# Rope scores by two rounded products of stacked queries, modulation strips at the start, and a reordered tail, in a fused MLA, chunk-MLP and PEER layer

## The chip, the cores and the metric

The kernel runs on one core of a Trainium2 chip. The metric is the device time of one execution in microseconds; a kernel is timed several times and the median is given. The engines are TensorE (PE in the profile, with its weight loads as PEld), VectorE (DVE), ScalarE (ACT), GpSimd (POOL) and SyncE (SP), which mostly issues transfers.

## The reference

One layer is computed for 128 prompt tokens and 1024 sample tokens of width 1024. Cut to what matters:

```python
mod = silu(c) @ w_mod + b_mod            # six rows of 1024: shift1, scale1, gate1, shift2, scale2, gate2
h = x * (1 + scale1) + shift1
z = h @ w_in                             # 1024 -> 512 + 512 + 384 + 256 + 64
a_out = gelu(ua) * (w_s @ standardize(gelu(va)) + b_s)
q = rms_norm(q_lat) @ w_qb               # 4 heads, 128 columns without position, 64 with (rope)
ckv = rms_norm(kv_lat); k_rope = rope(k_rope)
s = q_nope @ k_nope.T + rope(q_rope) @ k_rope.T          # 128 cached keys + 1024 own ones
b_out = softmax(s * scale) @ v
x = LN1(alpha * x + gate1 * (concat(a_out, b_out) @ w_o))
h2 = x * (1 + scale2) + shift2
q = (h2 @ w_pq).reshape(T, 8, 2, 128)    # PEER: 8 heads, two halves
s = q . sub_keys                         # 128 sub-keys per half
i_top, s_top = top 16 of each half; the best 16 of the 256 sums; g = softmax of these
peer = sum_k g_k * gelu(u[id_k] . h2) * v[id_k]          # 16384 experts
y = LN2(alpha * x + gate2 * peer)
```

The outputs are y for prompt and samples, and ckv and k_rope of the prompt.

## The kernel before, in words

`build()` runs three blocks one after the other, each with a program per engine, and all engines meet between blocks: `mixer_inputs` (0 to 360 us), `middle` (360 to 1196 us) and `experts` (1196 to 3364 us). Tokens go in nine tiles of 128: tile 0 is the prompt, 1 to 8 the samples (`LAST` is 8).

**`mixer_inputs`.** SyncE issues all loads in one order: four chunks of w_mod (2 MB each, 1024 x 512), the tokens of two tiles, the cached keys, w_in in four pieces of columns (512, 512, 384, 320), then eight small weights, among them those of the latents and of the queries. TensorE first multiplies each chunk by silu(c) of two conditionings (L555); VectorE copies the two rows (L380), TensorE turns them into columns (L548, `columns`), and VectorE makes `modc` and `sp1` of them (L382, L384), which releases `mod_ready`. Then ScalarE modulates the tokens and `project(i)` multiplies them by the pieces of w_in (L491), for tile 0 each piece behind a wait for its load. Its third piece waits for `lat_ready` of the tile before. `project(0)` and `project(1)` stand ahead of `finish(0)`; VectorE's work for tile 0 waits for all small weights (`wl`). `finish(i)` (L500 to L535) makes queries, keys, values and the gated MLP, and transposes the rope part of the queries (L535), which ScalarE copies to `slots`. Once tile 0's latents are made, ScalarE stores them and waits for the store. GpSimd waits for `mod_ready`, clears halves of `krT` and a tile of zeroes, and writes 33.5 MB of zeroes with 48 transfers, four in flight (L286, L292), to the table of PEER gates `g_dram`; these go by another queue than SyncE's loads.

**`middle`.** Work goes in slots n = 4 i + h of tile i and head h, 36 with attention and eight more. In a slot, TensorE turns the probabilities of head h (`turned`, L970), multiplies the scores of the next head (`dots`: for each of three groups of 384 keys one product of the positionless part, L953, and one of the rope part, L956, both f32), and multiplies the values (L983); VectorE finds the maximum, ScalarE takes the exponential and normalises (L1162). In between stands the work of earlier tiles, in a fixed order per slot: `mix` (output projection), `turn` (L913: transposes of the tile after the first layer norm, which ScalarE modulates, L1097), `query` (L931: products with w_pq), `score` (L941), and on VectorE `residual_in`, `residual_out` (the layer norm's two halves), `lists` (top 16 of a head pair) and `decode`; ScalarE's `spread` (L1127) widens a list of indices and `root` (L1136) takes the layer norm's square root. Results of TensorE's side work share two banks in the order of the table `W`, which `number` fills, so each waits until the one two places ahead is read. The modulations 1 to 5 are multiplied in the first slots (`EARLY_MOD`) in four strips of 32 columns (L861) with a bias product each (L863). Slots 36 to 43 are the tail: lists of tiles 7 and 8, and then 32 units that route the last two tiles' gates by one-hot products.

**`experts`** multiplies all 16384 experts' rows densely, by f32 halves in a rounded format (fp32r), and is as it was.

Of the kernel before, what the change touches and what calls it, by code (L numbers as in the profile page):

```python
# [112 lines left out]
def build(nc, a):  # L113
# [11 lines left out]
    with es:  # L125
# [14 lines left out]
        with ExitStack() as mid:  # L140
            big = sb(mid, "big", [P, KT * H * P * 2])
            krT = sb(mid, "krT", [P, 2, KT * P])
# [14 lines left out]
def place(pool, slots, g_dram, placed, d, h, first=0, last=TOPK):  # L157
# [4 lines left out]
    for k in range(h * TOPK + first, h * TOPK + last):  # L162
# [4 lines left out]
            compute_op=ALU.add).then_inc(placed[d], 16)  # L167


def mixer_inputs(nc, a, sb, sem, PS, ident, modc, sp1, silu, slots, carry, work, big, krT, kT, vv, front, mod_in, g_dram):  # L170

    with ExitStack() as c:
# [24 lines left out]
        qr = sb(c, "qr", [P, H * ROPE])  # L197
# [11 lines left out]
        sel = sb(c, "sel_a", [3, 2])  # L209
# [3 lines left out]
        mrow = free[0:3, D:3 * D].rearrange("p (c d) -> p c d", c=NM)  # L213
# [5 lines left out]
        zero_set = sem("a_zset")  # L219
        cl, wl = sem("a_small"), sem("a_weights")  # L220
        kl, zl = sem("a_kv"), [sem(f"a_in{n}") for n in range(len(Z))]
        silu_ready, m_used, m_row, m_cols, m_made, mod_ready, sel_ready, id0, id1 = (sem(f"a_{n}") for n in (
            "silu", "mused", "mrow", "mcols", "mmade", "mod", "sel", "id0", "id1"))
# [5 lines left out]
        trl, tra, trq, qlT_ready, ao_ev, q_ev, k_ev, v_ev, qr_ready, qr_ev = (sem(f"a_{n}") for n in (  # L229
            "trl", "tra", "trq", "qlT", "ao", "qev", "kev", "vev", "qr", "qrev"))  # L230
# [4 lines left out]
        with nc.Block() as block:  # L235
            @block.sync
            def _(sp):
                sp.dma_start(cond[:, :, :], a["cond"]).then_inc(cl, 16)
                sp.dma_start(mrow[2:3, :, :], a["b_mod"]).then_inc(cl, 16)
# [13 lines left out]
                for half in range(2):  # L253
                    sp.dma_start(krT[half * ROPE:(half + 1) * ROPE, half, P:2 * P], a["ckrT"]).then_inc(wl, 16)
# [5 lines left out]
                sp.wait_ge(z_ready, NT * 4)  # L260
                sp.dma_start(pre[:, 0, :], a["w_mod2"][0, :, :]).then_inc(mod_in[0], 16)
# [7 lines left out]
            def _(pool):  # L269
                pool.memset(ident[:, :], 0.0).then_inc(id0, 1)  # L270
                pool.wait_ge(id0, 1)
                pool.affine_select(out=ident[:, :], in_=ident[:, :], compare_op=ALU.not_equal, fill=1.0,
                                   base=0, pattern=[[-1, P]], channel_multiplier=1).then_inc(id1, 1)
                pool.wait_ge(id1, 1)
# [19 lines left out]
                for k in range(4):  # L294
                    pool.wait_ge(zeroed[k], (NZ // 4 + P // TB) * 16)

# [10 lines left out]
            def dve_tile(dve, i, m):  # L307
# [39 lines left out]
                dve.tensor_copy(ckT[:, :, :], PS[7][:, 0:KK * P].rearrange("p (k t) -> p k t", k=KK))  # L347
                for half in range(2):
# [236 lines left out]
def middle(nc, a, sb, sem, PS, ident, modc, sp1, silu, slots, carry, work, first_in, big, krT, kT, vv, front, mod_in, x1_dram, gate_dram, g_dram, placed):  # L585
# [14 lines left out]
    for n in range(NSLOT):  # L600
# [13 lines left out]
        if h == 2:  # L614
            if 0 <= i - 2 < NT:
                number("score", i - 2, 2)
# [29 lines left out]
    with ExitStack() as c:  # L646
# [99 lines left out]
        with nc.Block() as block:  # L746
# [90 lines left out]
            def _(pe):  # L837
# [169 lines left out]
                for n in range(NSLOT):  # L1007
# [7 lines left out]
                    if n < NH:  # L1015
                        values(n)
# [1104 lines left out]
```

## Time and profile before

| | us |
|---|---|
| median of 3 runs | 3360.21 |
| fastest, slowest run | 3357.39, 3365.18 |
| the profiled execution | 3366.01 |
| its span | 3364.2 |
| `mixer_inputs` | 0 to 360.4 |
| `middle` | 360.4 to 1196.4 |
| `experts` | 1196.4 to 3364.2 |

The page gives 97% of the span as busy for TensorE, 77% for VectorE, 37% for ScalarE and 47% for GpSimd. The mean granted TensorE clock is 0.986 of full. A share over the whole span says little here, as each block has its own limits: TensorE is busy for 345.7 of the mixer's 360.4 us, for 780.5 of the middle block's 836.0 and for 2130.7 of the experts' 2167.8. The page's table of slices shows the transfers busy at nine tenths at the start (394 GB/s), then at a tenth or less while the mixer's later tiles are multiplied.

### The profile page before, as it was taken

To read this page: it belongs to the slowest core of one execution; us is meant where nothing else is said; L and a number is where in the kernel's file an instruction comes from. 1 tells how busy PE (TensorE), PEld (TensorE's weight loads), DVE (VectorE), ACT (ScalarE), POOL (GpSimd) and SP (SyncE) were. 2 spreads that over 40 slices of the span, in tenths; PEclk is the share of its full clock that TensorE was granted. 3 is DMA by queue.
4 is the path that set the end of the run, shared out by engine and by line. 5 is a ranking of instruction groups with operands and counts; after the bars stand their busy time and mean duration, and the time that the engine had idled before them with its cause. 6 is when DMAs were issued, how large, how long until landed. Compare 5 with 4: busy or idle time off the path is not lost.

```text
span 3364.2 us, 46369 instructions
## 1 busy us (share of the span) xinstructions
PE 3256.9 (97%) x17064; PEld 2748.8 (82%) x17064; DVE 2591.4 (77%) x5323; ACT 1238.0 (37%) x2289; POOL 1572.3 (47%) x969
## 2 busy tenths in 40 slices
PE   8999999999997979999999999999999999999996
PEld 3566467778877679989899999998999999999996
DVE  0232247887877979999999888899999998888865
ACT  1232333433332843333333333333333433333333
POOL 1100002688777058888888888432333332222201
PEclk9999899999998989999999999999999999999998
DMA  9600635666666599999999999998998999898943
GB/s 394 259 21 20 238 151 179 173 172 187 182 193 174 215 331 350 340 345 351 351 352 357 352 346 373 387 361 342 358 369 343 369 361 354 344 354 347 359 161 115
DMA packets 290763, 952.91 MB, mean 283 GB/s; under 512 B 92905, under 2 KB 146281, under 8 KB 231793
## 3 DMA queue, kind: packets, MB, share of 16 engines
q1 hardware_dynamic: 154322, 513.36, 41.4%
q0 software_dynamic: 135936, 436.53, 37.4%
q8 instruction: 132, 2.16, 0.3%
q14 instruction: 85, 0.70, 0.1%
q10 hardware_dynamic: 288, 0.16, 0.0%
HBM read 888.70 MB, written 61.24 MB: 282 GB/s over the span
## 4 chain that ended last, share of the span: by engine, by line
PE 54%; DVE 6%; DMA 3%; issue 1%; ACT 0%; SPq 0%; DVEq 0%; ACTq 0%
PE bank L1688 27%; PE bank L1702 27%; DMA work<-in_u 3%; DVE ring L1815 1%; DVE acc L1832 1%; DVE uL L2001 1%; DVE vL L1996 1%; DVE ga L2028 0%; DVE cL L1993 0%; ACT uR L1775 0%; DVE slots L1937 0%; DMA work<-x_scratch 0%; ACT vR L1767 0%; DVE st L1961 0%; DVE slots L1958 0%
## 5 line engine op out<-in xcount | busy, mean ns | idle before, releaser
L1649 POOL DMA_INDIRECT ring<-in_uv,slots x384 | 580.9, 1513 | 784.8 <-DVE carry L1832 676.7
L163 POOL DMA_INDIRECT g_cells<-slots x384 | 715.6, 1864 | 336.2 <-DVE slots L1414 218.0
L1688 PE MATMUL bank<-hR,uR 128*128 128x384 f32 x2048 | 688.7, 336 | 20.4 <-DVE uL L2001 20.3
L1688 PE MATMUL bank<-hR,uL 128*128 128x384 f32 x2048 | 688.1, 336 | 0.0
L1688 PE MATMUL bank<-hL,uR 128*128 128x384 f32 x2048 | 686.7, 335 | 0.0
L1761 ACT ACTIVATE cR<-ga 128x384 fp32r<-128x384 f32 x256 | 134.6, 526 | 947.4 <-PE bank L1702 670.7
L1702 PE MATMUL bank<-vR,cR 128*128 128x512 f32 x1536 | 477.5, 392 | 0.7 <-DVE slots L1937 0.7
L1702 PE MATMUL bank<-vR,cL 128*128 128x512 f32 x1536 | 476.0, 391 | 0.0
L1702 PE MATMUL bank<-vL,cR 128*128 128x512 f32 x1536 | 475.7, 391 | 0.0
L1815 DVE CUSTOM_DVE_ANT_0 ring<-ring,slots 128x1024 f32<-128x1024 f32 x384 | 467.8, 1255 | 3.9 <-DMA ring<-in_uv,slots 3.8
L1688 PEld LDWEIGHTS bank<-hR,uR 128*128 128x128 f32 x2048 | 385.2, 188 | 33.4 <-DVE uL L2001 23.7
L1688 PEld LDWEIGHTS bank<-hL,uR 128*128 128x128 f32 x2048 | 385.1, 188 | 9.4
L1688 PEld LDWEIGHTS bank<-hR,uL 128*128 128x128 f32 x2048 | 384.9, 188 | 0.0
L1702 PEld LDWEIGHTS bank<-vL,cR 128*128 128x128 f32 x1536 | 288.3, 188 | 64.5
L1702 PEld LDWEIGHTS bank<-vR,cL 128*128 128x128 f32 x1536 | 288.1, 188 | 62.8
L1996 DVE TENSOR_TENSOR vL<-work,vR 128x1024 fp32r<-128x1024 f32 x256 | 313.0, 1223 | 33.8 <-ACT vR L1767 33.3
L1832 DVE SCALAR_TENSOR_TENSOR carry<-ring,cs,carry 128x1024 f32<-128x1024 f32 x254 | 326.4, 1285 | 9.1
L2001 DVE TENSOR_TENSOR uL<-work,uR 128x1024 fp32r<-128x1024 f32 x256 | 311.8, 1218 | 19.4 <-ACT uR L1775 19.3
L1702 PEld LDWEIGHTS bank<-vR,cR 128*128 128x128 f32 x1536 | 284.7, 188 | 44.2 <-issue 0.9
L1775 ACT ACTIVATE uR<-work 128x1024 fp32r<-128x1024 f32 x256 | 267.7, 1046 | 18.0 <-DMA work<-in_u 17.6
L931 PE MATMUL bank<-slots,work 128*128 128x128 f32 x2304 | 263.9, 276 | 7.1 <-ACT slots L1097 6.2
L931 PEld LDWEIGHTS bank<-slots,work 128*128 128x128 f32 x2304 | 260.7, 193 | 10.0 <-issue 8.0
(305 smaller groups left out, 4093.8 us busy)
## 6 DMA issues: line engine op xcount, KB each, us to landing
work<-in_u SPq DMA_DIRECT2D x256, 512.0 KB, 6.2
work<-in_v SPq DMA_DIRECT2D x256, 512.0 KB, 7.0
work<-in_w_pq SPq DMA_DIRECT2D x36, 2048.0 KB
work<-in_w_o SPq DMA_DIRECT2D x18, 2048.0 KB
g_cells<-work POOLq DMA_DIRECT2D x32, 768.0 KB, 7.1
work<-g_blocks SPq DMA_DIRECT2D x32, 768.0 KB, 12.1
work<-g_cells SPq DMA_DIRECT2D x32, 768.0 KB, 9.3
g_blocks<-big SPq DMA_DIRECT2D x8, 2048.0 KB, 6.3
```

The lines of the kernel that those rows point to most:

```text
L163: pool.indirect_dma_start(out=cells_of(g_dram, i), out_offset=bass.IndirectOffsetOnAxis(ap=slots[:, i, D + k:D + k + 1].bitcast(U32), axis=0),
L931: mm = pe.matmul(ps[:, l * P:(l + 1) * P], w[:, at:at + P], slots[:, i, k * P:(k + 1) * P], start=(k == 0), stop=(k == DK - 1))
L1649: pool.indirect_dma_start(out=ring[:, k % R, :], out_offset=None, in_=a["uv"], in_offset=bass.IndirectOffsetOnAxis(ap=ids[:, k // P, k % P ...
L1688: mm = pe.matmul(A[t][:, 0:CW], w[:, t, k, :], h[:, k, :], start=(k == 0 and w is uR and h is hR), stop=(k == DK - 1 and w is uL))
L1702: mm = pe.matmul(ACC[2 * tt + half][:, :], w[:, t, tt * P:(tt + 1) * P], v[:, t, half * 512:(half + 1) * 512], start=(m == 0 and w is cR a ...
L1761: act.activation(cR[:, x % 2, :], ga[:, x % 2, :], ACT.Copy).then_inc(c_r, 1)
L1775: act.activation(uR[:, x % 2, :, :], uw[:, x % 2, :, :], ACT.Copy).then_inc(u_r, 1)
L1815: dve.tensor_tensor_reduce(out=ring[:, k % R, 0:D], in0=ring[:, k % R, 0:D], in1=whole(STILES[k // P]), scale=1.0, scalar=0.0, op0=ALU.mul ...
L1832: dve.scalar_tensor_tensor(accS[t], ring[:, k % R, D:2 * D], one, accS[t], ALU.mult, ALU.add).then_inc(v_done, 1)
L1996: dve.tensor_tensor(vL[:, x % 2, :], vw[:, VBUF[x], :], vR[:, x % 2, :].bitcast(F32), ALU.subtract).then_inc(v_l, 1)
L2001: dve.tensor_tensor(uL[:, x % 2, :, :], uw[:, x % 2, :, :], uR[:, x % 2, :, :].bitcast(F32), ALU.subtract).then_inc(u_l, 1)
```

## The change

Six things change, all in the first two blocks.

1. The first four modulation chunks and modulation 0 are multiplied in strips (`strips`): eight products, each into one of four groups of 32 rows, with the bias as a product ahead of them; VectorE copies all 128 rows, and the column sums add the strips.
2. Rope scores: `krT` is kept in the rounded format as a high part (in both halves of the partitions) and a low part (in the first half, zero in the other). The queries are stacked as [high; low], so q x high and q x low give the f32 product but for the smallest term. Each group has one f32 product and two rounded ones. The mixer leaves the rope queries untransposed in `slots`; `high` (ScalarE) and `low_part` (VectorE) make the stack, TensorE turns it at the end of slot h = 2 of the tile before (`rope`, four transposes), and ScalarE copies it to `qT`.
3. Modulations 1 to 5 have no bias product; VectorE adds a bias tile as it copies the result (`row`), which GpSimd fills at the end of the mixer.
4. In slots with h = 2 the values of the head go between the two halves of `turn` and ahead of the query (`among`).
5. In the tail, `residual_out(LAST)` follows `residual_in(LAST)` at once, `root(LAST)` goes to the end of slot 36, `score(7, 2)` goes behind the turn of tile 8, and the spreads of tile 7 go to the ends of their slots.
6. Buffers move; GpSimd clears one part of `krT` ahead of the zero writes instead of two.

The core of the diff:

```diff
+                def strips(ps, w):
+                    for k in range(DK):
+                        q = 32 * (k % 4)
+                        mm = pe.matmul(ps[q:q + 32, :], silu_4[:, k, :], w[:, k * 512:(k + 1) * 512],
+                                       start=(0 < k < 4), stop=(k >= 4))
+                    mm.then_inc(m_used, 1)
...
                 for ch in range(NM):
                     pe.wait_ge(mod_in[ch], 16)
-                    for k in range(DK):
-                        mm = pe.matmul(PS[ch][0:2, :], silu[:, k, :], wm[ch][:, k * 512:(k + 1) * 512],
-                                       start=(k == 0), stop=(k == DK - 1))
-                    mm.then_inc(m_used, 1)
+                    strips(PS[ch], wm[ch])
...
                 pool.wait_ge(mod_ready, 1)
-                pool.memset(krT[ROPE:P, 0, :], 0.0).then_inc(zero_set, 1)
+                pool.memset(krT[ROPE:P, 1, :].bitcast(F32), 0.0).then_inc(zero_set, 1)
                 pool.wait_ge(zero_set, 1)
-                pool.memset(krT[0:ROPE, 1, :], 0.0).then_inc(zero_set, 1)
+                pool.memset(zero, 0.0).then_inc(zero_set, 1)
                 pool.wait_ge(zero_set, 2)
-                pool.memset(zero, 0.0).then_inc(zero_set, 1)
-                pool.wait_ge(zero_set, 3)
...
-                for pair in range(2):
-                    mm = pe.transpose(PS[7][:, pair * P:(pair + 1) * P], qr[:, pair * P:(pair + 1) * P], ident[:, :])
-                mm.then_inc(trq, 1)
...
-                        at = DK * P + (h // 2) * P
-                        pe.matmul(PS[b][:, 0:w], slots[:, i, at:at + P], krT[:, h % 2, ks],
-                                  start=False, stop=True).then_inc(s_ready, 1)
+                        q = qT[:, h * P:(h + 1) * P]
+                        pe.matmul(PS[b][:, 0:w], q, krT[:, 0, ks], start=False, stop=False)
+                        pe.matmul(PS[b][:, 0:w], q, krT[:, 1, ks], start=False, stop=True).then_inc(s_ready, 1)
...
-                    pe.matmul(ps[0:32, :], silu_4[0:1, DK, :], bias_row(ch), start=False, stop=True).then_inc(w_mm, 1)
+                    mm.then_inc(w_mm, 1)
...
                     if h == 2:
-                        if 0 <= i - 2 < NT:
+                        if 0 <= i - 2 < NT and i - 1 != LAST:
                             score(i - 2, 2)
                         if 0 <= i - 1 < NT:
                             turn(i - 1, 0)
+                            if among:
+                                values(n, 0, 3)
                             turn(i - 1, 1)
+                            if among:
+                                values(n, 3)
+                        if i - 1 == LAST:
+                            score(i - 2, 2)
                         if 0 <= i - 2 < NT:
                             query(i - 2, 3)
+                        if i + 1 < NT:
+                            rope(i + 1)
...
+                def high(i):
+                    if i == 1:
+                        act.wait_ge(w_mm, W["rope", 0] + 1)
+                    if i >= 2:
+                        act.wait_ge(x1_ready, i - 1)
+                    act.activation(q_pair[:, :, 0, :].bitcast(F32R), slots[:, i, D:].rearrange("p (h r) -> p h r", h=H),
+                                   ACT.Copy).then_inc(q_high, 1)
...
+                    if h == 0 and i - 1 == LAST:
+                        root(LAST)
...
+                    if (LAST - 1) * H <= n - 2 * H - 1 < LAST * H:
+                        spread(*divmod(n - 2 * H - 1, H))
...
+                def row(ch):
+                    w = W["mod", ch]
+                    dve.wait_ge(w_mm, w + 1)
+                    dve.tensor_tensor(mod_row(ch), PS[6 + w % 2][:, :], row_bias(front, ch),
+                                      ALU.add).then_inc(free[w % 2], 1)
...
                     if h == 0 and i - 1 == LAST:
                         residual_in(LAST)
+                        residual_out(LAST)
```

Where instructions move, the order of an engine's program shows it. TensorE at the program's start, before; L555 are the chunks' products (2 rows of result), L548 the column sums, L469 the cached keys:

```order
L555 MATMUL bank<-big,silu 2x512 x16
L548 MATMUL bank<-sel_a,work 128x2 x4
L555 MATMUL bank<-slots,silu 2x512 x8
L548 MATMUL bank<-sel_a,work 128x2 x4
L555 MATMUL bank<-slots,silu 2x512 x8
L548 MATMUL bank<-sel_a,work 128x2 x8
L469 MATMUL bank<-cckT,work 128x128 x8
L475 MATMUL bank<-work,cckT 128x512 x2
```

After, L572 are the bias products, L567 the strips (32 rows), L560 the column sums:

```order
L572 MATMUL bank<-slots 32x512 x4
L567 MATMUL bank<-big,slots 32x512 x16
L560 MATMUL bank<-sel_a,work 128x2 x4
L567 MATMUL bank<-slots 32x512 x8
L560 MATMUL bank<-sel_a,work 128x2 x4
L567 MATMUL bank<-slots 32x512 x8
L560 MATMUL bank<-sel_a,work 128x2 x8
L487 MATMUL bank<-cckT,work 128x128 x8
L493 MATMUL bank<-work,cckT 128x512 x2
```

The counts of the chunks' products stay as they were; the four bias products stand ahead of all chunks, and the results have 32 rows instead of 2.

TensorE in a slot with h = 2 of a steady tile, from the last group's scores to the query, before; L953 and L956 are the scores, L970 the turned probabilities, L983 the values, L941 a score of PEER, L913 the turn, L931 the query:

```order
L953 MATMUL bank<-big,slots 128x384
L956 MATMUL bank<-krT,slots 128x384
L970 MATMUL bank<-ident,pr 128x128 x3
L983 MATMUL bank<-big,prT 128x128 x9
L941 MATMUL bank<-front 128x128 x4
L913 MATMUL bank<-ident,front 128x128 x8
L931 MATMUL bank<-slots,work 128x128 x32
```

After; L978, L981 and L982 are the scores, L995 the turned probabilities, L1008 the values, L957 the score of PEER, L929 the turn, L947 the query:

```order
L978 MATMUL bank<-big,slots 128x384
L981 MATMUL bank<-krT,qT 128x384
L982 MATMUL bank<-krT,qT 128x384
L995 MATMUL bank<-ident,pr 128x128 x3
L957 MATMUL bank<-front 128x128 x4
L929 MATMUL bank<-ident,front 128x128 x4
L1008 MATMUL bank<-big,prT 128x128 x3
L929 MATMUL bank<-ident,front 128x128 x4
L1008 MATMUL bank<-big,prT 128x128 x6
L947 MATMUL bank<-slots,work 128x128 x32
```

The values went from ahead of the score of PEER to behind each half of the turn, and each group of scores has three products.

ScalarE in slots 36 to 38, before; L1127 is the spread, L1132 the exponentials of the candidates, L1118 a copy of scores, L1136 the root, L1111 a copy of queries, L1097 the modulated turn:

```order
L1127 ACTIVATE front<-itb 128x1024
L1132 ACTIVATE fs<-fs 128x128
L1118 ACTIVATE carry<-bank 128x512
L1127 ACTIVATE front<-itb 128x1024
L1136 ACT_TABLE_LOAD
L1136 ACTIVATE sd<-ve 128x1
L1111 ACTIVATE front<-bank 128x512
L1127 ACTIVATE front<-itb 128x1024
L1118 ACTIVATE carry<-bank 128x512
L1097 ACTIVATE slots<-bank,modc,sp 128x128 x8
L1111 ACTIVATE front<-bank 128x512
```

After; L1163 is the spread, L1168 the exponentials, L1154 the copy of scores, L1172 the root, L1147 the copy of queries, L1133 the modulated turn:

```order
L1163 ACTIVATE front<-itb 128x1024
L1168 ACTIVATE fs<-fs 128x128
L1154 ACTIVATE carry<-bank 128x512
L1172 ACT_TABLE_LOAD
L1172 ACTIVATE sd<-ve 128x1
L1147 ACTIVATE front<-bank 128x512
L1163 ACTIVATE front<-itb 128x1024
L1133 ACTIVATE slots<-bank,modc,sp 128x128 x8
L1154 ACTIVATE carry<-bank 128x512
L1147 ACTIVATE front<-bank 128x512
```

One spread before the root is gone from there, and the modulated turn comes behind one spread and ahead of the scores' copy.

## Rows read from the trace of the kernel before

**Rows 1.** Windows: us, busy (count) of PE, PEld, DVE, ACT, POOL, PEclk, DMA, GB/s.

```profile
0.00:48.27 48.27, 38.20 (x116) 13.38 (x117) 3.23 (x7) 6.78 (x16) 5.46 (x11) 0.96 0.98 375
450.00:990.00 540.00, 531.69 (x3458) 427.81 (x3457) 414.06 (x1793) 197.44 (x478) 332.57 (x208) 1.00 0.61 176
1196.40:3364.20 2167.80, 2130.68 (x10752) 1937.24 (x10752) 1913.57 (x2687) 805.16 (x1251) 1125.90 (x653) 0.99 0.92 338
```

**Rows 2.** Timeline of PE at the start: start us, us, instructions, [idle <-releaser].

```profile
33.61 7.03 PE L555 MATMUL bank<-slots,silu 128*2 128x512 f32 x16
48.27 23.36 PE L491 MATMUL bank<-front,carry 128*128 128x512 f32 x64
94.67 0.49 PE L500 MATMUL bank<-ident,ql 128*128 128x128 f32 x3
121.70 11.33 PE L491 MATMUL bank<-front,carry 128*128 128x384 f32 x32 [3.11 <-DVE work L340]
```

**Rows 3.** The loads' issues and landings, by line, L241 and L247.

```profile
L241 SPq DMA_DIRECT2D slots<-in_w_mod x2: 432/586/741, 2.5 to 2.9; - x2
DMA to landing us min/median/max: 7.8/14.5/21.1
...
L247 SPq DMA_DIRECT2D front<-in_w_in x4: 3130/5261/16461, 6.4 to 31.3; - x4
DMA to landing us min/median/max: 18.4/24.3/32.3
```

**Rows 4.** Timeline of DVE and of POOL at the factors' end.

```profile
42.77 0.17 DVE L384 TENSOR_SCALAR sp<-modc 128x16 f32<-128x16 f32 x1
...
47.21 2.36 POOL L286 DMA_DIRECT2D g_cells<-work  x4 [0.32 <-POOL work L280]
```

**Rows 5.** DMA queues from 50 to 51.5, then 53 to 56: packets, MB, share.

```profile
q0 software_dynamic: 19, 0.12, 19.6%
...
q0 software_dynamic: 163, 0.90, 71.5%
q1 hardware_dynamic: 161, 0.38, 31.6%
```

**Rows 6.** Timeline of PE in the middle block's first slots: modulations.

```profile
370.12 3.12 PE L861 MATMUL bank<-front 128*32 128x512 f32 x16
...
385.83 1.92 PE L861 MATMUL bank<-work,front 128*32 128x512 f32 x16
387.69 1.04 PE L863 MATMUL bank<-front 1*32 1x512 f32 x2
```

**Rows 7.** Timeline of PE in a steady slot (tile 8, h = 2).

```profile
964.71 0.27 PE L966 MATMUL bank<-ident,on 128*128 128x128 f32 x1
...
965.48 0.81 PE L953 MATMUL bank<-big,slots 128*128 128x384 f32 x2
...
969.35 0.49 PE L970 MATMUL bank<-ident,pr 128*128 128x128 f32 x3
969.68 2.17 PE L983 MATMUL bank<-big,prT 128*128 128x128 f32 x18
...
974.92 7.38 PE L931 MATMUL bank<-slots,work 128*128 128x128 f32 x64 [0.83 <-ACT slots L1097]
```

**Rows 8.** Chain of waits: start us, us, what; one piece of the experts block.

```profile
1281.19 4.18 PE bank L1688 x24
```

**Rows 9.** Timeline of ACT around the same slot.

```profile
962.67 0.37 ACT L1162 ACTIVATE on<-bank,ri 128x128 f32<-128x128 f32 x1
```

**Rows 10.** Timeline of PE in slots 36 to 38, then of ACT there.

```profile
1031.16 2.05 PE L941 MATMUL bank<-front 128*128 128x128 f32 x8 [4.17 <-ACT front L1111]
1035.14 1.09 PE L913 MATMUL bank<-ident,front 128*128 128x128 f32 x4 [1.94 <-DVE front L1318]
1042.20 1.12 PE L913 MATMUL bank<-ident,front 128*128 128x128 f32 x4 [5.97 <-ACT carry L1118]
...
1027.96 1.06 ACT L1127 ACTIVATE front<-itb 128x1024 bf16<-128x1024 bf16 x1 [21.85 <-DVE itb L1340]
```

More of the change, by code:

```diff
@@ L295, in _ @@
                     pool.wait_ge(zeroed[k], (NZ // 4 + P // TB) * 16)
+                pool.wait_ge(z_ready, NT * 4)
+                for ch in range(1, 6):
+                    pool.memset(row_bias(front, ch), 0.0).then_inc(zero_set, 1)
+                for ch in range(1, 6):
+                    pool.wait_ge(zero_set, 2 + ch)
+                    for m in range(2):
+                        pool.dma_start(row_bias(front, ch)[m:m + 1, :], a["b_row"][ch:ch + 1, :]).then_inc(bias_in, 16)
+                pool.wait_ge(bias_in, 10 * 16)
             def rotate(dve, out, ps, heads):
@@ L364, in dve_tile @@
                 if m == 0:
[L365 removed]
+                    dve.tensor_copy(slots[:, 0, D:], ps).then_inc(qr_ready, 1)
                 else:
@@ L575, in _ @@
                 finish(pe, NT - 2)
-                pe.wait_ge(mod_in[0], 32)
+                pe.wait_ge(mod_in[0], 3 * 16)
                 pe.wait_ge(gelu_u, NT)
-                for k in range(DK):
-                    mm = pe.matmul(PS[0][0:2, :], silu[:, k, :], pre[:, 0, k * 512:(k + 1) * 512],
-                                   start=(k == 0), stop=(k == DK - 1))
-                mm.then_inc(m_used, 1)
+                pe.matmul(PS[0][0:32, :], silu_4[0:1, DK, :], carry[0:1, 512:2 * 512], start=True, stop=False)
+                strips(PS[0], pre[:, 0, :])
                 finish(pe, NT - 1)
@@ L598, in number @@
             WEIGHTS.append(key)
+    number("mod", 1)
+    number("rope", 0)
     for n in range(NSLOT):
@@ L972, in turned, with values @@
                         mm.then_inc(t_ready, 1)
-                def values(n):
+                def values(n, first=0, last=NKS // P):
                     i, h = divmod(n, H)
                     kt0 = 1 if i else 0
-                    if n:
+                    if n and first == 0:
                         pe.wait_ge(n_ready, n)
                     nk = 3 * groups(n) if i else 1
-                    for k in range(nk):
+                    for k in range(first, min(last, nk)):
                         if k % 3 == 0:
@@ L1004, in scatter @@
                         mm.then_inc(sc_mm, 1)
+                mod(1)
+                rope(0)
                 dots(0)
@@ L1014, in _ @@
                         turned(n, 2, 3)
-                    if n < NH:
+                    among = n < NH and h == 2 and i >= 1
+                    if n < NH and not among:
                         values(n)
@@ L1452, in _ @@
                         highest(n + 1)
-                    if h == 1 and 0 <= i - 1 < NT:
+                    for what, ch_ in EARLY_MOD.get(n, ()):
+                        if what == "mod":
+                            row(ch_)
+                    if h == 1 and 0 <= i - 1 < LAST:
                         residual_out(i - 1)
```

181 lines of the change are left out of this document (107 added, 74 removed).

## The prediction

> **What bounds the kernel now.** I read the busy times by stretch first. In the experts block TensorE computes for 2130.7 of 2167.8 us [rows 1], and the diff touches nothing in it, so I carry it over unchanged. In the steady part of the middle block (450 to 990) TensorE is busy for 531.7 of 540 us, VectorE for 414.1, ScalarE for 197.4 [rows 1]: a product that goes there is time that goes, as long as no other engine is close behind. Then I read TensorE's timeline from the start. A modulation chunk is eight f32 products in 16 passes and takes 7.03 us, and the chunks run without a wait behind each other until the factors are ready: VectorE makes the last one at 42.77 [rows 2, 4]. The first projection starts at 48.27, and the first tile is finished from 94.67 on [rows 2]. Third I asked whether the loads could serve an earlier start: the last modulation chunk is issued at 2.9 and lands at 24.0; the four pieces of w_in are issued from 6.4 to 31.3, the last lands 18.4 later, at 49.7 [rows 3]. So TensorE is late, not the loads. This makes the start the place where most can be won, and, as the next part shows, lost.
>
> **The start: strips.** Before, the eight products of a chunk fill two rows of the result. After, they go in four strips of 32 columns that run beside each other, as the other five modulations do already: 16 such passes take 3.12 us at the block's beginning, where all products are slower, and 1.92 a little later [rows 6]. The chunks are then bound by their landing. The last lands at 24.0, the products take 3 us, the copy of VectorE, the column sums (about 1 us) and the two small operations behind them 2.5 us: the factors are ready at 29.5 instead of 42.9 (28.5 to 32).
>
> GpSimd waits for these factors before it zeroes the cell table (48 transfers, four in flight, 33.5 MB). Before, its first transfer is issued at 47.21, 4.3 us after the factors; the queue shows 19 packets between 50.0 and 51.5, so packets flow from about 51 [rows 4, 5]. One memset of 1.16 us is dropped, so they flow from 29.5 + 8.1 − 1.2 = 36.4. Before, w_in had landed at 49.7, just ahead of them. Now 13.3 us of loading (49.7 − 36.4) are still to come, at the 375 GB/s of the start [rows 1] some 5.0 MB: 70% of the second piece, the third, the fourth, and behind these the small weights.
>
> What do loads get beside zeroes? From 53 to 56 both queues had work: 163 packets of the zero queue against 161 of the loads, though these hold 0.90 and 0.38 MB [rows 5]. So they take turns, packet for packet, and one turn of both on 16 engines takes 3 × 16/162 = 0.296 us, with load packets of 2.4 KB; for the 2, 1.5 and 1.3 KB of w_in I take 0.28. A piece is 128 rows of 8 stretches, 1024 packets, 64 turns. Left are 45 + 64 + 64, and about 64 for the small weights: the second piece lands at 36.4 + 12.6 = 49, the third at 67, the fourth at 85, the weights at 103. A projection costs TensorE (94.67 − 48.27)/2 = 23.2 us, of which two pieces take 13.9 [rows 2]. The first tile's projection ends 4 us behind the fourth piece, at 89; the second tile's first two pieces at 103; its other two wait for the latents of tile 0, which VectorE begins only when the weights are in (about 6 us: 109), and take 9.3. Finishing tile 0 starts at 118 instead of 94.7: +23. Behind it TensorE lost 3.11 us at 121.70 to a ScalarE that waited for a small store in the same traffic [rows 2]; the store now falls among the last and smaller zero writes, and I count half of that wait as gone: **+21.**
>
> Bounds: if the loads kept their full rate, the first projection would start 12.8 us earlier (48.27 − 35.5, the factors plus keys and values): −13. On the other side, one zero packet took 71.5% of 3 × 16/163 us, 0.21 [rows 5]; with two of them for one of the loads a turn takes 0.49, the fourth piece lands at 36.4 + 173 × 0.49 = 121, and tile 0 is finished from 121 + 4 + 13.9 + 9.3 = 148: +54. I take the measured one-to-one.
>
> The Trainium skill says on this (page "DMA: Bandwidth & Descriptors", section "Queues, rings and completion order") that each DMA engine goes round the queues that it has work for and drains a whole packet, typically of about 9 to 17 descriptors, from one before it switches. The trace counts what it calls packets at 163 to 161, which fits even turns; if zeroes drained 17 descriptors to 9 of the loads, a turn would cost 0.28 + 0.9 × 0.21 = 0.47 by this estimate, and the start +50 or so, near the third rival below.
>
> **The mixer.** The queries' rope part is no longer transposed there: 2 transposes × 9 tiles, 0.11 us each (three take 969.35 to 969.68 [rows 7]), −2.0. The last modulation goes from 7.03 to 1.92 + 1.04 for a bias product [rows 2, 6]: −4.1. TensorE is what this block waits for once it runs, so **−6.1**.
>
> **Modulations 1 to 5 and tile 0.** Five bias products of 1x512, of two passes each, leave TensorE: 1.04 us for one of the later ones, just under 1 where the next product follows at once, and less than twice that for the one in the slow beginning [rows 6]: 4 × 0.97 + 1.8 = 5.7, −5.7. Added are two sets of four rope transposes, 0.9, and ScalarE's copy of the turned queries ahead of the first score, 0.8: **−4**. VectorE now evicts these rows with an addition; it has room there.
>
> **Eight sample tiles, 32 slots.** Six f32 products of 128x384 take 965.48 to 969.35, 0.645 each [rows 7]. One with rounded operands is not in this block, but in the experts: 24 in 4.18 us, 0.174 each [rows 8]. Each of three groups per slot swaps one f32 product for two rounded ones: 0.645 − 0.348 = 0.297, in a slot 0.89, in a tile 3.57; four transposes of the stacked queries cost 0.44. In the slot with h = 2 the query product waits 0.83 for the turned tile that ScalarE modulates [rows 7]; the values that now stand in between fill this wait, but as earlier work of VectorE and ScalarE sets when that tile is ready, not all of the slot's gain reaches the query. I take 0.3 off: 3.57 − 0.44 − 0.3 = 2.8 a tile, times 8: **−22.4.** What is late next? ScalarE's normalisation of the slot before ends at 963.04, 1.67 ahead of the transposes that need it at 964.71 [rows 7, 9]; 0.89 of it is used. VectorE and ScalarE get, per tile, one subtraction, one copy and one eviction of about 0.5 us more and lose none. Bounds: −8, if these engines set the pace after a third of the gain; −33 (0.297 × 3 × 36, and no loss), if nothing else binds.
>
> **The tail.** In slots 36 to 38 TensorE waits 4.17, 1.94 and 5.97 us, since tile 8's layer norm stands behind two lists of tile 7 on VectorE and two spreads on ScalarE (one had waited 21.85 for its list) [rows 10]. After, the norm's second half comes ahead of both lists and the spreads go to the ends of their slots. One list still stands ahead of the modulated tile, as ScalarE meets the first spread before it. Of 12.1 us of waits I take 60%, 7.2, as won (3 to 10): **−7.2**. From there the queries run on TensorE without gaps to the one-hot phase, which moves along as a whole.
>
> **Sum.** +21 − 6.1 − 4 − 22.4 − 7.2 = −18.7. The profiled execution took 3366.0 us (span 3364.2), so 3347.3; the median of the runs is 5.8 lower, 3360.2, and so I predict **3341**.
>
> **Rivals.** *Loads unharmed* (start −13 instead of +21): 3307. For it: the loads' packets are queued long before, w_in from 6.4 on [rows 3], and an early zero packet might have to line up behind them. Against it: 163 to 161. *VectorE and ScalarE take the pace* (tiles −8 instead of −22): 3356. For it: VectorE is busy 77% in the steady part and its lists sit before the h = 2 slot's work; against it: 1.67 us of slack and no wait named for VectorE outside h = 2. *The loads starve* (slower): the mechanism is the early zero stream ahead of w_in; its place is the first projection, its price +54 (two zero packets in each turn), and it turns the total positive from about +40 on, when tile 0 is finished later than about 134. At +54: 3374. For it: the zero queue holds four transfers and never runs dry, and its packets are the larger ones; against it, the same 163 to 161.
>
> **How the numbers follow.** Forecast 55% (its own range 3330 to 3353), loads unharmed 17%, slower pace 18%, starvation 10%. Within 0.2%, about what a measurement here can tell from no change, is 3353.5 to 3367: a part of the slower pace, of the forecast's upper edge and of a milder starvation, 13%; slower 11%, faster 76%. The range runs from 3303, just below the loads-unharmed case, to 3367: some 5% of the cases lie below it and 11% above.
>
> **What would show it.** Right: the zero queue's first packets near 36; TensorE idle between the pieces of the first projection, by 10 us and more ahead of the third and the fourth; the fourth piece landing near 85; tile 0 finished from about 118; two rounded products of about 0.17 us in each group and a steady tile 2.8 us shorter; no wait of 6 us in the tail; the experts at 2168. Wrong: a first projection without gaps (then 3307), or a fourth piece that lands past 110 (then no gain); steady tiles that keep their period with TensorE waiting for VectorE or ScalarE.

## The result, and the profile after

In 20 runs each, beside each other, the changed kernel takes 3354.28 us (median, 3345.49 to 3360.89) and the kernel before 3365.16: a ratio of 0.9965, 95% interval 0.9958 to 0.9973. It is faster, by 11 us. The forecast was 3341, which is 24 us under this median of before. The profiled execution took 3354.05 us (span 3352.3), against 3366.01 (3364.2): 11.9 us less in the spans, where the prediction summed 18.7.

The start went as forecast. TensorE's timeline of the first 130 us (columns as in [rows 2]):

```profile
35.82 7.10 PE L509 MATMUL bank<-front,carry 128*128 128x512 f32 x16 [0.84 <-DMA front<-in_w_in]
51.25 10.04 PE L509 MATMUL bank<-front,carry 128*128 128x512 f32 x16 [8.33 <-DMA front<-in_w_in]
68.58 8.20 PE L509 MATMUL bank<-front,carry 128*128 128x384 f32 x16 [7.29 <-DMA front<-in_w_in]
85.26 7.53 PE L509 MATMUL bank<-front,carry 128*128 128x320 f32 x16 [8.48 <-DMA front<-in_w_in]
...
118.99 0.49 PE L518 MATMUL bank<-ident,ql 128*128 128x128 f32 x3
```

The first projection waits 8.33, 7.29 and 8.48 us for its last three pieces. The fourth is in at 85.26; tile 0 is finished from 118.99, where [rows 2] have 94.67. The queues from 45 to 48, beside the three rows of [rows 5]:

```profile
q0 software_dynamic: 167, 0.93, 73.9%
q1 hardware_dynamic: 168, 0.33, 28.2%
```

The loads get as many packets as the zero writes, and 0.33 of 1.26 MB.

At the mixer's end a wait is new. TensorE behind modulation 0:

```profile
359.89 1.04 PE L596 MATMUL bank<-carry,slots 1*32 1x512 f32 x2
360.86 1.92 PE L567 MATMUL bank<-front,slots 128*32 128x512 f32 x16
366.27 0.55 PE L518 MATMUL bank<-ident,ql 128*128 128x128 f32 x3 [3.49 <-DVE work L354]
```

L596 and L567 are modulation 0, now 2.9 us instead of 7.03; L518 begins the last tile's finishing, for which VectorE (L354) has no latents yet.

In the steady part a group of scores is one f32 product and two rounded ones:

```profile
586.15 0.81 PE L978 MATMUL bank<-big,slots 128*128 128x384 f32 x2
586.50 0.64 PE L981 MATMUL bank<-krT,qT 128*128 128x384 f32 x1
586.98 0.34 PE L982 MATMUL bank<-krT,qT 128*128 128x384 f32 x1
587.15 0.81 PE L978 MATMUL bank<-big,slots 128*128 128x384 f32 x2
```

From 586.15 to the next group at 587.15 are 1.00 us, instead of the 1.29 of two f32 products in [rows 7]. But in the slot with h = 2 a wait has come. First TensorE, then ScalarE, then VectorE, in the slot with h = 2 of tile 4:

```profile
664.49 0.60 PE L929 MATMUL bank<-ident,front 128*128 128x128 f32 x4
664.93 0.83 PE L1008 MATMUL bank<-big,prT 128*128 128x128 f32 x6
667.85 0.87 PE L929 MATMUL bank<-ident,front 128*128 128x128 f32 x4 [2.08 <-ACT carry L1154]
...
666.25 1.05 ACT L1163 ACTIVATE front<-itb 128x1024 bf16<-128x1024 bf16 x1 [1.96 <-DVE itb L1399]
667.21 0.58 ACT L1154 ACTIVATE carry<-bank 128x512 f32<-128x512 f32 x1
...
666.02 0.20 DVE L1399 CAST itb<-front 128x64 bf16<-128x64 uint32 x1
```

TensorE's second half of the turn (667.85) waits 2.08 us for the copy L1154 (667.21), which frees its bank. The copy stands on ScalarE behind the spread L1163, and the spread has idled 1.96 us for VectorE's list, ready at 666.02. TensorE's waits from 450 to 990 (line, what it waited for, us in all, times, longest):

```profile
PE bank L929 <- ACT carry L1154: 12.2, 6, 2.4
PE bank L991 <- ACT on L1198: 2.5, 2, 2.1
```

In the kernel before, the same view has 5.8 us in seven waits, of the query product for the modulated turn (0.83 us in [rows 7]), and 1.8 us in seven for that copy:

```profile
PE bank L931 <- ACT slots L1097: 5.8, 7, 0.8
PE bank L913 <- ACT carry L1118: 1.8, 7, 0.3
```

The new waits cost more than their own length. Here are two stretches of the changed kernel behind such a wait, the first behind one that ended at 593.71, the second behind the one shown above (columns as in [rows 1], TensorE's granted clock third from the end):

```profile
593.80:597.10 3.30, 3.30 (x30) 3.30 (x31) 3.13 (x15) 2.66 (x8) 2.69 (x3) 1.00 0.27 0
668.20:671.50 3.30, 3.30 (x18) 3.30 (x17) 3.13 (x14) 2.39 (x7) 2.69 (x3) 0.50 0.28 0
```

Behind the second wait the clock stood at 0.50, the lower of its two levels (1.2 instead of 2.4 GHz). The tile that holds it (slots 16 to 19) took 75.8 us, the tiles on either side 74.1, with the same wait. It happened once more, behind the wait at 818; the kernel before has no such stretch in its steady tiles.

In the tail one wait of three is left, with the query product right behind it:

```profile
1028.88 2.08 PE L957 MATMUL bank<-front 128*128 128x128 f32 x8 [5.88 <-ACT slots L1133]
1030.75 8.57 PE L947 MATMUL bank<-slots,work 128*128 128x128 f32 x64
```

The query product at 1030.75 stood at 1043.69 before. From there on nothing changes: the first experts product is 13.1 us earlier, 1189.44 instead of 1202.52, and the rest of the span takes 1.2 us more; it has a stretch at the lower clock among the experts (0.50 from 1429.4 to 1432.7) where the kernel before has 1.00.

How late the changed kernel stands against the one before, at the same instruction of both timelines (us, minus is earlier):

| finishing of tile 0, 1, 8 begins | slot 4, 7, 15, 23, 31, 35 ends | first experts product | end |
|---|---|---|---|
| +24.3, +19.1, +17.0 | +10.7, +7.6, +1.4, −1.1, −3.2, −5.4 | −13.1 | −11.9 |

### The profile page after: what moved, and what is told of

Its sections match the earlier page's. It is cut to its first block, busy times and chain, and to the rows that moved or that the text cites. A ratio compares the mean times of both kernels' runs of the same rounds, so it can differ in the third digit from the quotient of the medians.

```text
span 3352.3 us, 46437 instructions
## 1 busy us (share of the span) xinstructions
PE 3221.0 (96%) x17082; PEld 2754.6 (82%) x17082; DVE 2597.2 (77%) x5340; ACT 1240.0 (37%) x2294; POOL 1572.1 (47%) x983
## 4 chain that ended last, share of the span: by engine, by line
PE 53%; DVE 6%; DMA 4%; issue 1%; ACT 1%; SPq 0%; DVEq 0%; ACTq 0%
PE bank L1766 27%; PE bank L1780 26%; DMA work<-in_u 3%; DVE ring L1893 1%; DVE acc L1910 1%; DVE uL L2079 1%; DVE vL L2074 1%; DVE ga L2106 0%; DVE cL L2071 0%; ACT uR L1853 0%; ACT vR L1845 0%; DVE slots L2015 0%; DMA work<-x_scratch 0%; DVE st L2039 0%; DVE slots L2036 0%
## 5 line engine op out<-in xcount | busy, mean ns | idle before, releaser
L163 POOL DMA_INDIRECT g_cells<-slots x384 | 707.2, 1842 | 320.2 <-DVE slots L1473 201.1
L1845 ACT ACTIVATE vR<-work 128x1024 fp32r<-128x1024 f32 x256 | 267.6, 1045 | 0.0
L947 PE MATMUL bank<-slots,work 128*128 128x128 f32 x2304 | 263.4, 276 | 1.1 <-DMA work<-in_w_pq 1.1
```

Of the source, the lines that this page charges most:

```text
L163: pool.indirect_dma_start(out=cells_of(g_dram, i), out_offset=bass.IndirectOffsetOnAxis(ap=slots[:, i, D + k:D + k + 1].bitcast(U32), axis=0),
L947: mm = pe.matmul(ps[:, l * P:(l + 1) * P], w[:, at:at + P], slots[:, i, k * P:(k + 1) * P], start=(k == 0), stop=(k == DK - 1))
L1845: act.activation(vR[:, x % 2, :], vw[:, VBUF[x], :], ACT.Copy).then_inc(v_r, 1)
```

## The experiments

The theories: **S**, the early zero writes slow the loads, one packet for one packet; **Q**, the late spread in ScalarE's queue takes the steady tiles' gain. All ratios are against the kernel before, run on the same chip; all experiments but one are edits of the changed kernel (0.9965). "Tile" is the time of one steady tile, slot 7 to slot 31 over six: 76.20 before, 74.40 changed.

**1. Zero writes held.** GpSimd waits for the last of the first loads:

```diff
                 pool.wait_ge(mod_ready, 1)
+                pool.wait_ge(wl, nw * 16)
```

> The changed kernel, with one more wait: GpSimd zeroes the gate table only once the small weights, the last of the first loads, have landed. Theory S (the early zero writes slow the loads, the loads hold the first tiles): the pieces of w_in land by about 50 as in the kernel before, the first projection runs without a gap, tile 0 is finished from about 82 instead of 119, a wait of about 3 us for ScalarE's small store may come back, and the kernel is 30 to 37 us faster than the changed one: about 0.986 to 0.988 of the kernel before. Rival R1 (the mixer has another bound behind the loads, VectorE's and ScalarE's chain per tile or the end of the zero writes): tile 0 is early, but the gain shrinks until the block's end to under 15 us, 0.992 or more.

3320.01 us, 0.9875 (0.9858 to 0.9891). TensorE at the start:

```profile
35.22 23.36 PE L510 MATMUL bank<-front,carry 128*128 128x512 f32 x64
58.42 23.36 PE L510 MATMUL bank<-front,work 128*128 128x512 f32 x64
81.62 0.49 PE L519 MATMUL bank<-ident,ql 128*128 128x128 f32 x3
```

Both projections run through, tile 0 is finished from 81.62, and 36 of its 37 us are still there at the experts' first product (1153.54). The early zero writes did slow the loads, as S has it (its one packet for one packet is the third experiment's question), and nothing behind takes the gain away. The tile is 74.42: what goes on there has nothing to do with the start.

**2. Shorter rows in the zero writes.**

```diff
-                    pool.dma_start(g_dram[1][at:at + P * ZW, :].rearrange("(p c) o -> p (c o)", p=P),
-                                   zero).then_inc(zeroed[b % 4], 16)
+                    rows = g_dram[1][at:at + P * ZW, :].rearrange("(p c) o -> p (c o)", p=P)
+                    for part in range(2):
+                        ks = slice(part * ZW // 2, (part + 1) * ZW // 2)
+                        pool.dma_start(rows[:, ks], zero[:, ks]).then_inc(zeroed[b % 4], 16)
```

> The changed kernel, with each of the first 32 zero transfers cut into two of half the row length (3 KB instead of 6 KB in one stretch), as many bytes in flight. Theory S in its stronger form (one packet of either queue in turn): one turn is shorter by half of a zero packet's 0.21 us, so the third and fourth piece of w_in follow each other by about 10 us instead of the 16.7 of the changed kernel, the fourth is in by about 66 instead of 85, tile 0 is finished from about 94, and the kernel is about 20 us faster than the changed one, 0.990 to 0.991 of the kernel before. Rival R2 (the two queues share by bytes or by time): the pieces land as in the changed kernel, and the time stays within 3 us of it, 0.9965.

3348.87 us, 0.9952 (0.9935 to 0.9968): neither forecast. The queues from 45 to 48:

```profile
DMA packets 381, 1.27 MB, mean 423 GB/s; under 512 B 32, under 2 KB 222, under 8 KB 381
...
q0 software_dynamic: 191, 0.98, 78.1%
q1 hardware_dynamic: 190, 0.29, 25.8%
```

The edit did not do what it was to do. Of the 381 packets, 222 are under 2 KB; the loads' 190 account for all but the 32 under 512 B. So 159 of the zero queue hold its 0.98 MB, 6.2 KB each: a packet holds two rows of 3 KB now. Turns stayed one to one, 191 to 190, and only a few more tiny packets stand in them; pieces three and four follow each other by 15.3 us. As a test of the packets' size it is void. Its profile has 10 us gained at the first experts product and 7 lost inside the experts. Part of the gain is not the packets' doing: between 35 and 38 its zero queue moves nothing yet, while that of the changed kernel moves 125 packets. The loss is left open.

**3. Wide rows in the loads,** the other side of the same question:

```diff
-                for n, (at, w) in enumerate(Z):
-                    sp.dma_start(w_in[:, :, at:at + w], a["w_in"][:, :, at:at + w]).then_inc(zl[n], 16)
+                for k in range(DK):
+                    sp.dma_start(w_in[:, k, :], a["w_in"][:, k, :]).then_inc(zl[0], 16)
...
-                        pe.wait_ge(zl[n], 16)
+                        pe.wait_ge(zl[0], DK * 16)
```

> The changed kernel with w_in loaded in eight pieces of whole rows (one stretch of 6.9 KB per partition and piece, 1024 packets in all) instead of four pieces of columns (stretches of 1.3 to 2 KB, 4096 packets); the first projection waits for all of them. Zero writes start as early as in the changed kernel. Theory S1 (the two queues take turns packet for packet, whatever a packet holds): about 42 turns of 0.5 us are left when the zeroes start, w_in is in by about 58 instead of 85, the first projection runs without a gap, tile 0 is finished from about 104 instead of 119, and the kernel is about 15 us faster than the changed one, 0.992 of the kernel before. Rival R2 (the queues share by bytes or by time, loads get a quarter of the traffic): w_in is in no earlier than about 85, the projection starts only then, tile 0 is finished from about 131, and the kernel is about 12 us slower than the changed one, 1.000.

3337.76 us, 0.9926 (0.9899 to 0.9953). The queues from 40 to 43, then TensorE:

```profile
q0 software_dynamic: 104, 0.64, 50.7%
q1 hardware_dynamic: 103, 0.63, 49.9%
...
56.88 26.49 PE L509 MATMUL bank<-front,carry 128*128 128x512 f32 x64 [20.23 <-DMA front<-in_w_in]
83.21 23.36 PE L509 MATMUL bank<-front,work 128*128 128x512 f32 x64
106.41 0.49 PE L518 MATMUL bank<-ident,ql 128*128 128x128 f32 x3
```

Again one to one, 104 to 103, but now each side moves half of the bytes. w_in is in at 56.88 (58 forecast) though the zero writes start as early as in the changed kernel; tile 0 is finished from 106.41. The queues share by packets, not by bytes, and not by time either: in the changed kernel their shares were 73.9 and 28.2%. That is the Trainium skill's rule (page "DMA: Bandwidth & Descriptors", section "Queues, rings and completion order": an engine switches between queues at packets' ends), and every window here, 163 to 161, 168 to 167 and 103 to 104, agrees with it, if a turn of either queue holds as many of what the profile counts as packets.

**4. The spread late.** In slots with h = 2, ScalarE's spread goes behind the modulated turn:

```diff
-                    if 0 <= n - 2 * H - 1 < (LAST - 1) * H:
+                    if h != 2 and 0 <= n - 2 * H - 1 < (LAST - 1) * H:
                         spread(*divmod(n - 2 * H - 1, H))
...
+                        if 0 <= n - 2 * H - 1 < (LAST - 1) * H:
+                            spread(*divmod(n - 2 * H - 1, H))
                     if n + 1 < NH:
                         exp(n + 1)
```

> The changed kernel, with ScalarE's spread of a list moved, in the slots with h = 2 alone, from ahead of the scores' copy to behind the modulated turn. Theory Q (the 2.08 us that TensorE waits in three of the tiles ahead of the second half of the turn are ScalarE's queue: the copy that frees the bank stands behind a spread that waits for VectorE's list): these waits go, every steady tile is shorter than the 76.2 us of before by about 4 us instead of 2.1 on average, and the kernel is 8 to 14 us faster than the changed one, 0.992 to 0.994 of the kernel before. Rival V (VectorE's work in the slots h = 1 and 2 sets the pace): the wait comes back at another line, with VectorE as its releaser, and the gain is under 4 us, 0.9955 or more.

3334.99 us, 0.9918 (0.9901 to 0.9935): 16 us, even above Q's range. The tile is 71.94, 4.3 shorter than before. The six waits of 12.2 us are gone; the first of TensorE's waits from 450 to 990 now:

```profile
PE bank L991 <- ACT on L1198: 2.6, 2, 2.1
PE bank L936 <- ACT carry L1154: 2.3, 1, 2.3
PE bank L995 <- ACT prT L1191: 0.5, 1, 0.5
```

VectorE does not set the pace: no wait for it has come in their place. The order of ScalarE's queue made the waits, and its end also ended what followed them: between slots 7 and 35 this profile gains 16.7 us on the changed kernel's, 12.2 of them the waits and about 3.3 the two stretches at the lower clock, of which it has none in its steady tiles. By the Trainium skill (page "PSUM — Partial Sum Buffer", section "Engine vs sequencer instructions") that queue is strictly first in, first out; the trace agrees, as L1154 began 0.09 us before the spread's end at 667.30 and not while the spread idled.

**5. The same in the kernel before.** The same move, all but the tail's.

> The kernel before, with the same spread moved behind the modulated turn in the slots with h = 2 (all but the tail's). Theory Q': the spread becomes a wait only where TensorE reaches the turn before VectorE's list is ready, which needs the shorter score products; in the kernel before only the 0.83 us per tile ahead of the query can go: 0 to 6 us faster, 0.998 to 1.000. Rival: the order of ScalarE's queue held the kernel before as well, and this edit alone gives 10 us or more, 0.997 or less.

3364.22 us, 0.9993 (0.9979 to 1.0006), tile 76.20 to the hundredth, and the 5.8 us ahead of the query stay. The spread did no harm while TensorE arrived late enough; the change's shorter scores, and the values that went behind the turn (7.), made it a wait.

**6. Without the low product.**

```diff
-                        pe.matmul(PS[b][:, 0:w], q, krT[:, 0, ks], start=False, stop=False)
-                        pe.matmul(PS[b][:, 0:w], q, krT[:, 1, ks], start=False, stop=True).then_inc(s_ready, 1)
+                        pe.matmul(PS[b][:, 0:w], q, krT[:, 0, ks], start=False, stop=True).then_inc(s_ready, 1)
```

> The changed kernel without the product of the queries with the keys' low part (so the rope scores lose their small terms): 0.174 us less for each of three groups in 32 slots, 16.7 us of TensorE's work. Theory Q (from the second tile on ScalarE's queue and with it VectorE's list set the pace in the slots with h = 2): the wait ahead of the second half of the turn grows instead, and the kernel gains under 6 us, 0.995 to 0.9965 of the kernel before. Rival P (TensorE's products set the pace, and the three waits of 2.08 us seen in the trace are all that is lost): 13 to 17 us faster than the changed kernel, 0.9915 to 0.9925.

3349.06 us, 0.9947 (0.9922 to 0.9972), 6 us under the changed kernel by the ratios and just outside Q's range; the interval covers Q's range and touches P's. The tile decides: 2.09 us of products per tile are gone (12 × 0.174), and it is 73.94, only 0.46 shorter. More than half of the rest came back as a wait:

```profile
PE bank L929 <- ACT carry L1153: 17.5, 6, 3.0
```

17.5 us instead of 12.2, 0.9 a tile. The other part is the clock: behind five of these six waits TensorE works at the lower level (0.50 from 658.9 to 662.2, for one), behind two of six in the changed kernel, and one such stretch makes a tile 1.6 us longer. In the steady tiles more speed on TensorE alone was worth a fifth of itself. Of the 9.9 us by which its profile leads the changed kernel's at the first experts product, 7.0 are there by the end of slot 7, ahead of these waits.

**7. Values first,** `among = False`, in the changed kernel and (8.) with both gains.

> The changed kernel, with all nine value products of the slots with h = 2 ahead of the score and the turn again, as in the kernel before. Theory Q: the values no longer stand between the halves of the turn, so 1.5 to 2 us more of work lie ahead of the bank that ScalarE frees late, its 2.08 us wait shrinks by that, and the 0.83 us ahead of the query come back: within 4 us of the changed kernel either way. Rival W (the interleaving itself brought the gain of the h = 2 slot): each of eight tiles loses 0.8 us and nothing is won at the other wait, 6 us slower than the changed kernel, 0.998 of the kernel before.

3355.41 us, 0.9973 (0.9962 to 0.9983); tile 74.20. Waits of 12.2 us became 4.8, and 5.8 ahead of the query came back. The tile is no longer than the changed kernel's, as Q has it; W's 0.8 us a tile do not show here.

**8. Both gains, with the values first.**

> The kernel with both gains (held zero writes, late spread), with the values of the slots with h = 2 ahead of the score and the turn as in the kernel before. Rival W of the fourth experiment in its place: now that no other wait covers it, the order of the values shows its worth. If they fill the wait ahead of the query, each of eight tiles loses 0.8 us without them, with that wait back in the trace: 6 us slower than the kernel with both gains. If ScalarE's late part is the bound instead, no difference beyond 2 us.

3318.15 us, 0.9869 (0.9844 to 0.9894), tile 73.49:

```profile
PE bank L948 <- ACT slots L1134: 5.8, 7, 0.8
PE bank L930 <- ACT carry L1155: 1.8, 7, 0.3
```

**9. Both gains:** the edits of the first and the fourth experiment together.

> The changed kernel with both edits that gained alone: zero writes held until the small weights have landed, and the spread of the slots with h = 2 behind the modulated turn. If the two causes lie in different blocks and are independent, their gains of 32 and 16 us add: first experts product about 56 us earlier than in the kernel before, 0.983 of its time. Rival (in the early-start kernel the tiles lose the gain again, since GpSimd's scatters or VectorE set the pace of the last tiles): no better than the first experiment by more than 6 us, 0.986.

3306.04 us, 0.9821 (0.9795 to 0.9848), 48 us under the changed kernel by the ratios: 0.0144, where the two edits alone give 0.0090 and 0.0047. They add, within the intervals. This is the version that beats both. Against it the eighth run shows what the values' order is worth: 1.5 us a tile, 12 us between the two medians and 16 by the ratios, twice the 0.8 a tile of the expectation, but only once the spread no longer holds the bank; before that, nothing (7.).

**10. The old tail** (layer norm behind the lists, root in slot 37, spreads at the slots' beginnings); the score of tile 7 stays behind the turn of tile 8.

> The changed kernel with the tail's layer norm, root and spreads in the order of the kernel before (VectorE: the norm's second half behind two lists; ScalarE: root in slot 37, spreads at the beginning of their slots); the score of tile 7 stays behind the turn of tile 8. If the tail's reordering gives what the traces say, 7.6 us come back: 0.9985 to 0.999 of the kernel before, with waits of 4 to 6 us for TensorE in slots 36 to 38. Rival (the one-hot phase or GpSimd's scatters take up a late or early tail): within 2 us of the changed kernel.

3360.04 us, 0.9979 (0.9966 to 0.9992), 5 us above the changed kernel by the ratios, though the intervals overlap; TensorE's waits in the tail:

```profile
1027.01 1.94 PE L929 MATMUL bank<-ident,front 128*128 128x128 f32 x8 [7.90 <-DVE front L1371]
1034.98 2.07 PE L957 MATMUL bank<-front 128*128 128x128 f32 x8 [6.03 <-ACT slots L1133]
```

From slot 35 to the experts' first product this kernel is 1.1 us slower than the one before, the changed one 7.7 faster: the reordering brought what was forecast, 8.7 us between these two by their traces, 5 by the ratios.

**11. Modulation 0 twice.** Its bias product and its strips are made two times.

> The changed kernel, with the products of modulation 0 at the mixer's end made twice (2.9 us more of TensorE's work). If the 3.49 us that TensorE waits behind them are VectorE's and ScalarE's chain for the last tile's latents, the wait shrinks by 2.9 and nothing else moves: the last tile's finishing starts 17.0 later than in the kernel before, as in the changed kernel, so of the 4.1 us that the strips took off modulation 0 almost nothing was to be had. If the mixer is bound by TensorE there, it starts 2.9 later still.

3349.46 us, 0.9962 (0.9949 to 0.9976), no slower than the changed kernel. TensorE behind the second time:

```profile
363.10 1.04 PE L601 MATMUL bank<-carry,slots 1*32 1x512 f32 x2
364.07 1.92 PE L567 MATMUL bank<-front,slots 128*32 128x512 f32 x16
366.66 0.55 PE L518 MATMUL bank<-ident,ql 128*128 128x128 f32 x3 [0.67 <-DVE work L354]
```

2.9 us more work, and the wait is 0.67 instead of 3.49; finishing begins 17.4 us later than before, as without it (17.0). From the finishing of tile 1 to that of the last tile it is 214.3 us with one modulation 0 and with two, and 216.4 in the kernel before. There was almost nothing to be had from a shorter modulation 0.

## Why the prediction missed

By its terms, read from the table of lateness:

| term | forecast | measured |
|---|---|---|
| start, to the finishing of tile 1 | +21 | +19.1 |
| mixer | −6.1 | −2.1 |
| modulations, tile 0 | −4 | −6.3 |
| tiles 1 to 8 | −22.4 | −16.1 |
| tail | −7.2 | −7.7 |
| experts | 0 | +1.2 |
| sum | −18.7 | −11.9 |

- **Start: right.** The zero writes came early, the turns were one to one, the fourth piece came at 85 (85 forecast) and tile 0 at 119 (118). The wait behind the small store went altogether, where half had been counted, and with it a stretch at the lower clock behind it (0.50 from 121.6 to 124.9 in the kernel before). One trace does not give this term to the microsecond: five others with the same start have +15.5 to +21.5 at tile 1. *Loads unharmed* and *the loads starve* fell with it.
- **Tiles: the step that failed,** by 6.3 us, and it held two errors. The gain with nothing in the way was sized too small: 4.3 us a tile (experiment 4) where 2.8 were forecast, because the values' order is worth 1.5 and not a part of 0.83. And the loss in the slot with h = 2, put at 0.3 us a tile, was 2.0 in six of the tiles, and 1.6 more in the two behind whose waits the clock fell: 15.5 us where the prediction has 2.4. The prediction saw that earlier work of VectorE and ScalarE sets when the turned tile is ready, but checked the slack (1.67 us) only at the normalisation of the slot before, not at the spread that stands ahead of the bank's copy. *VectorE and ScalarE take the pace* was nearest in the trace, yet not as told: the wait was for VectorE's list, but through the order of ScalarE's queue, and a move in that queue cured it.
- **Mixer:** 4.0 us too much. −4.1 for modulation 0 were counted at full, though a chain of ScalarE and VectorE (the latents of the last tile) ran beside it. It had been hidden by the 7.03 us; 3.49 of it showed once they were gone. The prediction's own sentence, that TensorE is what this block waits for, was not checked at this place. The dropped transposes brought their part, 1.3 us from tile 1 to tile 7, 0.2 a tile.
- **Modulations:** the 2.3 us beyond the forecast are luck, as far as two traces of either kernel show. The stretch, from the last tile's finishing to the end of slot 4, took 60.5 us in the trace of before, but 54.4 in the fifth experiment's, which has the same instructions there: the granted clock from 360 to 420 was 0.86 in the one and 0.97 in the other. The changed kernel took 54.2 (clock 0.91), and in the eleventh experiment's trace 50.9 (0.97). At like clocks that is 3.5 us less, where 4 were forecast. The beginning "where all products are slower" was a stretch at the lower clock (0.50 from 370.8 to 380.9).
- **Tail:** near the forecast. 5.9 of the 12.1 us of waits are left, so 6.2 were won. TensorE's two turns there take 0.60 and 0.66 us instead of 1.09 and 1.12 [rows 10], which is another microsecond.
- **The base.** The forecast subtracted 5.8 us, as the profiled execution was that much above the three runs' median. In 20 runs that median is 5.0 higher. Of the 13.3 us by which 3341 misses 3354.3, 6.8 are the sum's, 5.0 are this, and 1.5 lie between the profiled executions and the medians and in the rounding of 3341.5. The bound of −33 for the tiles is −32.1 by its own factors, which changes nothing here.

## What to carry to other kernels

When a product gets shorter, look at each place where TensorE waits for a bank, and ask what stands ahead of the freeing copy in the other engine's queue, and for whom that waits: slack at one place says nothing of the next. Look at the clock behind such a wait too: here two waits of about 2 us cost 1.6 us more each. When an engine reaches a point earlier, ask which transfers that releases, and what they meet; here one more wait on a late load was worth more than the whole change. And take a short operation off the path only after looking at what runs beside it.

## What was not expected of the hardware

- Two busy queues took turns by packet to within 2% in every window looked at (168 to 167, 190 to 191, 103 to 104), so the length of the rows of a load sets its share: with 2 KB rows 0.33 of 1.26 MB, with 6.9 KB rows 0.63 of 1.27.
- Halving the rows of a GpSimd-issued write from 6 to 3 KB left its packets at about 6.2 KB.
- The granted clock fell behind some waits of TensorE of only 2 to 3 us: behind two of six of 1.8 to 2.4 us in the changed kernel, behind five of six of 2.8 to 3.0 us without the low product. The steady tiles of the kernel before, with waits of 0.8 us at most, and of the fourth experiment, without these waits, have no such stretch.
